# Slabs of the modulation product add up in PSUM rows of their own and are read out once per group

## The diff under test

The operand of the vectors gets zero columns on either side, and a slice of 20 columns is the stationary operand: it places the pair at rows 2j and 2j+1 of each column group, with j the number of the slab in its bank, and zeros elsewhere. All slabs of a bank in one group (slabs 0 to 18, then 19 to 23) are added into the same PSUM region. Each bank of each group is then copied by ScalarE once and summed by two products that have 20 columns. So 4 copies and 4 sums take the place of 24. The copies and sums stand in the token stage (behind unit g and at its end) and in the first two down stages of the second feed-forward layer; one slab moves from the token stage to the down stages.

```diff
@@ -30,7 +30,8 @@
 BIG = 1e30
 AREN = 31872
 MODS = LAYERS * 3 * D // SLAB
-MODS_EVEN = 20
+MODS_EVEN = 19
+MOD_COLS = 20
 NWF = 72 * (KT - 1) + P
 
 
...
@@ -161,11 +162,11 @@
                 split=True, apart=True, first=part == 0)
             add("down", {"it": 2, "ws": 2, "w8": 4, **full(0, 2, n=2), **free(0, 1, 2, 3, n=2)}, layer=f,
                 n=2 * n, step0=sum(PARTS[:part]), split=True, apart=True, final=part == len(PARTS) - 1,
-                mods=((2, 2, 1), (1, 0, 0))[f][part])
+                mods=((2, 2, 1), (2, 0, 0))[f][part])
         if f == 0:
             norm("H", "down", "mix1_norm", mods=2)
             units(["u", "q", "k"], at="H", era="odd", split=True, first=True, mods=3)
-            tok(["g", "v"], era="odd", split=True, final=True, mods=2)
+            tok(["g", "v"], era="odd", split=True, final=True, mods=1)
             add("sgu", {**full(0, 1, 2, 3), **free(0, 1, 2, 3)})
             jobs = [dict(n=4 * t + qb, t=t, qb=qb, nk=P * (qb + 1), last=qb == 3) for t in range(4) for qb in range(4)]
             add("fox", {**full(0, 2, n=8), **free(0, 2, n=8), **full(4, n=16), **free(4, n=16), **full(7, n=4),
...
@@ -289,7 +290,8 @@
     MFWD, MBWD = MASKS[:, 0, :], MASKS[:, 1, :]
     MODP = MASKS[:, :, :].rearrange("p a b -> p (a b)")
     EPSC = sb("EPSC", [P, 2])
-    SC = sb("SC", [P, KT, 2])
+    SCW = sb("SCW", [P, (KT + 1) * MOD_COLS - 2])
+    SC = SCW[:, MOD_COLS - 2:].rearrange("p (a b) -> p a b", b=MOD_COLS)[:, :, 0:2]
     MODT = sb("MODT", [P, LAYERS, 24, 2])
     MG = sb("MG", [P, KT, 2])
     LAM = sb("LAM", [P, LAYERS, 8])
...
@@ -618,6 +620,12 @@
 
         return XC[:, :, :] if i % 2 == 0 else H[:, :, T:TA]
 
+    def mod_rows(i):
+
+        group = int(i >= MODS_EVEN)
+        first = MODS_EVEN if group else 0
+        return group, (i - first) // 2, i - first < 2
+
     def pe_mod(pe, st, n, done=0):
 
         for i in range(st["mod"] + done, st["mod"] + done + n):
...
@@ -625,45 +633,44 @@
                 pe.wait_ge(sem("sc_ready"), 1)
                 pe.wait_ge(sem("mod_zero"), 1)
             pe.wait_ge(mod_loaded[i % 2], 16 * (i // 2 + 1))
-            wait(pe, sem("mod_out"), i - 1)
+            _, j, opens = mod_rows(i)
             for half in range(2):
                 for g in range(4):
                     k = 4 * half + g
-                    mm = pe.matmul(PS[32 * g:32 * g + 2, 4 + i % 2, 0:SLAB], SC[:, k, :], mod_slab(i)[:, k, :],
-                                   start=half == 0, stop=half == 1, skip_group_check=True)
+                    c = (k + 1) * MOD_COLS - 2 - 2 * j
+                    mm = pe.matmul(PS[32 * g:32 * g + MOD_COLS, 4 + i % 2, 0:SLAB], SCW[:, c:c + MOD_COLS],
+                                   mod_slab(i)[:, k, :], start=opens and half == 0, stop=half == 1,
+                                   skip_group_check=True)
             mm.then_inc(mod_used, 1)
-            if i:
-                pe_mod_sum(pe, i - 1)
-
-    def pe_mod_sum(pe, i):
-
-        pe.wait_ge(sem("mod_out"), i + 1)
-        ones = PC[:, PCOL["mod_sum"]:PCOL["mod_sum"] + 2]
+
+    def pe_mod_sum(pe, odd, turn):
+
+        pe.wait_ge(sem("mod_out"), turn + 1)
         for m in range(2):
-            c = SLAB + 4 * i + 2 * m
-            mm = pe.matmul(PS[:, 4 + i % 2, c:c + 2], MODP[:, m * P:(m + 1) * P], ones, start=True,
-                           stop=True, skip_group_check=True)
+            c = SLAB + MOD_COLS * m
+            mm = pe.matmul(PS[:, 4 + odd, c:c + MOD_COLS], MODP[:, m * P:(m + 1) * P],
+                           PC[:, PCOL["mod_sum"]:PCOL["mod_sum"] + MOD_COLS], start=True, stop=True,
+                           skip_group_check=True)
         mm.then_inc(sem("mod_summed"), 1)
 
-    def act_mod(act, st, n, done=0):
-
-        for i in range(st["mod"] + done, st["mod"] + done + n):
-            act.wait_ge(mod_used, i + 1)
-            wait(act, sem("mod_summed"), i)
-            act.activation(MODP[:, :], PS[:, 4 + i % 2, 0:SLAB], ACT.Copy).then_inc(sem("mod_out"), 1)
-
-    def dve_mod_save(dve, i0, i1):
-
-        dve.wait_ge(sem("mod_summed"), i1)
-        dve.wait_ge(sem("mod_out"), min(i1 + 1, MODS))
-        flat = MODT[:, :, :, :].rearrange("p a b c -> p (a b c)")
+    def act_mod_out(act, odd, turn, used):
+
+        act.wait_ge(mod_used, used)
+        wait(act, sem("mod_summed"), turn)
+        act.activation(MODP[:, :], PS[:, 4 + odd, 0:SLAB], ACT.Copy).then_inc(sem("mod_out"), 1)
+
+    def dve_mod_save(dve, group):
+
+        dve.wait_ge(sem("mod_summed"), 2 * (group + 1))
+        i0, i1 = ((0, MODS_EVEN), (MODS_EVEN, MODS))[group]
         for odd in range(2):
             a0, a1 = (i0 + 1 - odd) // 2, (i1 + 1 - odd) // 2
 
             def slabs_of(v):
-                return v.rearrange("p (a b c) -> p a b c", b=2, c=4)[:, a0:a1, odd, :]
-
-            dve.tensor_tensor(slabs_of(flat), slabs_of(PS[:, 4 + odd, SLAB:SLAB + 4 * MODS]),
+                return v.rearrange("p (a b m c) -> p a b m c", b=2, m=2, c=2)[:, a0:a1, odd, :, :]
+
+            new = PS[:, 4 + odd, SLAB:SLAB + 2 * MOD_COLS].rearrange("p (m a c) -> p a m c", m=2, c=2)
+            dve.tensor_tensor(slabs_of(MODT[:, :, :, :].rearrange("p a b c -> p (a b c)")), new[:, 0:a1 - a0, :, :],
                               slabs_of(PC[:, PCOL["b_mod"]:PCOL["b_mod"] + 4 * MODS]),
                               ALU.add).then_inc(sem("mod_saved"), 1)
 
...
@@ -808,6 +815,8 @@
                     if st.evs[u] == "bv" and 0 <= 6 * s + t - 1 < 6:
                         pe_key_turn(pe, st, 6 * s + t - 1)
             pe_mod(pe, st, int(u < st.mods), u)
+            if st.mods:
+                pe_mod_sum(pe, 1 - u, u)
 
     def pe_lru(pe, st):
 
...
@@ -885,7 +894,7 @@
 
     def pe_down(pe, st):
         if takes_ctx(st):
-            pe_mod_sum(pe, MODS - 1)
+            pe_mod_sum(pe, 1, 3)
         pe_mod(pe, st, min(st.mods, 1))
         ready = st["hid"] - st.n + 1
 
...
@@ -911,6 +920,8 @@
         if takes_ctx(st):
             pe_ctxsum(pe, st)
         pe_mod(pe, st, max(st.mods - 1, 0), 1)
+        if st["mod"] + st.mods == MODS and st.mods:
+            pe_mod_sum(pe, 0, 2)
         pe_split_unit(pe, st, 1, tile_of(HIDH), tile_of(HIDL), (hid_lo, ready), kb=st.n)
 
     def pe_ctxsum(pe, st):
...
@@ -1398,11 +1408,11 @@
             act.activation(RST[:, T:2 * T], PS[:, 6, :], ACT.Ln, bias=EPSC[:, 0:1], scale=1.0 / D).then_inc(freed[6], 1)
             act.wait_ge(freed[6], st["free", 6] + 1)
             act.activation(RST[:, T:2 * T], RST[:, T:2 * T], ACT.Exp, scale=-0.5).then_inc(rstd_ready, 1)
-        act_mod(act, st, max(st.mods - 1, 0), 1)
         if st.src == "load":
             act.wait_ge(loaded, 16)
             c0 = PCOL["c"]
-            act.activation(SC[:, :, :].rearrange("p a b -> p (a b)"), PC[:, c0:c0 + 16],
+            act.wait_ge(sem("mod_zero"), 1)
+            act.activation(SC, PC[:, c0:c0 + 16].rearrange("p (a b) -> p a b", b=2),
                            ACT.Silu).then_inc(sem("sc_ready"), 1)
 
     def act_ctx_hi(act, ly):
...
@@ -1566,13 +1575,13 @@
             if go_split(st, u):
                 act_split(act, st, u + 1, 1)
             if u < min(st.mods, 1):
-                act_mod(act, st, 1, u)
+                act_mod_out(act, 1, 0, MODS_EVEN - 1)
         if st.evs[0] == "g":
             for t in range(4):
                 act.wait_ge(sem("sgu_ms"), t + 1)
                 own.link(act.activation(GMS[:, t, :], GMS[:, t, :], ACT.Ln, bias=EPSC[:, 0:1], scale=1.0 / 64))
                 act.activation(GMS[:, t, :], GMS[:, t, :], ACT.Exp, scale=-0.5).then_inc(sem("sgu_rs"), 1)
-            act_mod(act, st, st.mods - 1, 1)
+            act_mod_out(act, 0, 1, MODS_EVEN)
 
     def wait_tok(eng, st, u, t):
         if t == st.nt - 1:
...
@@ -1653,14 +1662,15 @@
                                ARENA[:, bass.ds(i * (2 * T) + (KT + m) * T, T)], ACT.Copy).then_inc(hid_hi, 1)
 
     def act_down(act, own, st):
-        act_mod(act, st, min(st.mods, 1))
+        if st["mod"] + st.mods == MODS and st.mods:
+            act_mod_out(act, 0, 2, MODS - 1)
         if takes_ctx(st):
+            act_mod_out(act, 1, 3, MODS)
             act_ctxsq(act)
         for u in range(2 - st.final):
             for s in range(2):
                 act_split(act, st, u + 1, s)
             if u == 0:
-                act_mod(act, st, max(st.mods - 1, 0), 1)
                 if takes_ctx(st):
                     act_ctxsum(act, own)
 
...
@@ -3061,7 +3071,8 @@
     @block.vector
     def _(dve):
         own = Own(dve, sem("dve_step"))
-        dve.memset(PS[:, 4:6, 0:SLAB], 0.0).then_inc(sem("mod_zero"), 1)
+        dve.memset(PS[:, 4:6, 0:SLAB], 0.0)
+        dve.memset(SCW[:, :], 0.0).then_inc(sem("mod_zero"), 1)
         for st in stages:
             if st.kind in VECTOR:
                 VECTOR[st.kind](dve, own, st)
```

(11 more changed lines are left out.)

## The computation

```python
sc, scc = jax.nn.silu(c), jax.nn.silu(c_ctx)
for l in range(2):
    # w_mod[l]: 1024 x 3072
    shift, scale, gate = jnp.split(sc @ w_mod[l] + b_mod[l], 3, axis=-1)
    shift_c, scale_c, gate_c = jnp.split(scc @ w_mod[l] + b_mod[l], 3, axis=-1)
    h = rms_norm(x, norm_g[l]) * (1 + scale[:, None]) + shift[:, None]
    ...
```

## Where the time went without the edit

| What | Number |
| --- | --- |
| median of 3 runs | 3017.97 us (3014.79 to 3019.57) |
| profiled execution | 3016.16 us, span of its records 3014.5 us |
| TensorE busy | 2930.7 us, 97% of the span |
| products of the slabs (L632) | 384 matmuls of 128x256, 16 a slab; 80 to 85 ns for the load of 128x2 weights |
| sums of the slabs (L644) | 96 matmul records of 128x2, 4 a slab; median 190 ns for the load of 128x128 weights |
| copies of the slabs (L653) | 24 on ScalarE, 0.36 to 0.38 us in the stretches read |

### Profiler output for the unedited kernel

The page is one execution under the profiler, slowest core; times in us unless marked ns, Lnnn a source line. Parts: engine busy times, 40 slices in busy tenths (PEclk is TensorE's granted clock), DMA queues, the critical chain, the costliest instruction groups (busy, mean ns, idle before and its releaser), DMA issues.

```text
span 3014.5 us, 38698 instructions
## 1 busy us (share of the span) xinstructions
PE 2930.7 (97%) x15566; PEld 2419.8 (80%) x15566; DVE 1493.9 (50%) x2132; ACT 1152.7 (38%) x1828; POOL 162.7 (5%) x237
## 2 busy tenths in 40 slices
PE   9999999999999999999999899999999999999998
PEld 7878888787788887877888788868887788888677
DVE  5655445545464557366252533263355735353454
ACT  5444333525352344145233431163232643241352
POOL 1000000110000000100000400100001000210100
PEclk9999999999999999999999999999999999999999
DMA  5343232331322222211111311311113022221322
GB/s 183 125 154 109 100 126 87 134 127 41 126 98 98 98 91 70 85 48 32 49 57 64 84 63 56 107 52 63 56 63 103 17 80 79 98 98 63 118 75 84
DMA packets 45965, 260.94 MB, mean 87 GB/s; under 512 B 6840, under 2 KB 6848, under 8 KB 22016
## 3 DMA queue, kind: packets, MB, share of 16 engines
q1 hardware_dynamic: 30528, 204.30, 19.3%
q0 software_dynamic: 15296, 54.64, 5.7%
HBM read 250.44 MB, written 4.28 MB: 84 GB/s over the span
## 4 chain that ended last, share of the span: by engine, by line
PE 88%; DVE 7%; ACT 2%; DMA 1%; issue 1%; POOL 1%; DVEq 0%; SPq 0%; ACTq 0%; POOLq 0%
PE PS L858 14%; PE PS L859 14%; PE PS L860 14%; PE PS L835 7%; PE PS L837 7%; PE PS L836 7%; PE PS L796 3%; PE PS L798 3%; PE PS L797 3%; PE PS L1039 2%; DVE SMALL L2457 2%; PE PS L598 1%; PE PS L600 1%; PE PS L599 1%; PE PS L632 1%
## 5 line engine op out<-in xcount | busy, mean ns | idle before, releaser
L858 PE MATMUL PS<-HHX,WHX 128*128 128x512 f32 (+1 forms) x1440 | 504.3, 350 | 1.3 <-DVE WLX L2311 1.2
L859 PE MATMUL PS<-HL,WHX 128*128 128x512 f32 (+1 forms) x1440 | 503.7, 350 | 0.0
L1612 ACT ACTIVATE WHX<-W 128x2048 fp32r<-128x2048 f32 (+1 forms) x102 | 174.7, 1713 | 557.4 <-DMA W<-in_w 372.5
L860 PE MATMUL PS<-HHX,WLX 128*128 128x512 f32 (+1 forms) x1008 | 350.5, 348 | 0.0
L2311 DVE TENSOR_TENSOR WLX<-W,WHX 128x2048 fp32r<-128x2048 f32 x60 | 138.3, 2305 | 344.0 <-ACT WHX L1612 343.9
L858 PEld LDWEIGHTS PS<-HHX,WHX 128*128 128x128 f32 x1440 | 273.0, 190 | 39.3 <-DVE WLX L2311 2.1
L859 PEld LDWEIGHTS PS<-HL,WHX 128*128 128x128 f32 x1440 | 272.9, 190 | 35.0
L835 PE MATMUL PS<-HH,WH 128*128 128x512 f32 x672 | 261.5, 389 | 0.0
L836 PE MATMUL PS<-HL,WH 128*128 128x512 f32 x672 | 261.4, 389 | 0.0
L837 PE MATMUL PS<-HH,WL 128*128 128x512 f32 x672 | 261.4, 389 | 0.0
L2311 DVE TENSOR_TENSOR WL<-W,WH 128x2048 fp32r<-128x2048 f32 x68 | 155.6, 2289 | 178.2 <-ACT WH L1612 178.2
(11 more groups left out here) (539 smaller groups left out, 5901.1 us busy)
## 6 DMA issues: line engine op xcount, KB each, us to landing
W<-in_w SPq DMA_DIRECT2D x172, 1024.0 KB, 4.8
XC<-in_wm POOLq DMA_DIRECT2D x12, 1024.0 KB, 5.1
H<-in_wm POOLq DMA_DIRECT2D x12, 1024.0 KB, 5.9
W<-in_wb SPq DMA_DIRECT2D x24, 512.0 KB, 3.3
W<-in_w SPq DMA_DIRECT2D x8, 768.0 KB, 4.0
ARENA<-ARENA POOLq DMA_DIRECT2D x32, 128.0 KB, 2.0
ARENA<-mrow POOLq DMA_DIRECT2D x12, 256.0 KB, 4.1
PR<-in_nbias POOLq DMA_DIRECT2D x12, 256.0 KB, 3.1
```

Of the source, the lines that this page charges most:

```text
L858: pe.matmul(dst, wh[:, s, c], hi[:, k, t0:t1], start=k == 0, stop=False)
L859: pe.matmul(dst, wh[:, s, c], lo[:, k, t0:t1], start=False, stop=False)
L860: mm = pe.matmul(dst, wl[:, s, c], hi[:, k, t0:t1], start=False, stop=k == kb - 1)
L1612: act.activation(dst[:, s, 0:n], W[:, s, 0:n], ACT.Copy).then_inc(wh_ready[s], 1)
```

## Forecast, written ahead of the run

TensorE, busy for 97% of the span, was taken to bound the kernel. Waits of 11.8 us less 6.9 won made 4.9 slower; with 2 for loads and 1 for the clock it predicted 3025 us, range 3017 to 3032.

## Measured

Run time stayed within half a per cent, up by 0.35%.

The changed kernel took 3027.21 us (median of 10 runs, 3024.47 to 3032.96), the kernel before beside it 3018.77 us (10 runs, 3014.79 to 3025.57). The ratio is 1.0035, with a 95% interval from 1.0025 to 1.0045: slower, by 7.5 to 13.6 us.

The account below looks back on a forecast made before the run.

Parts of the forecast that it names:

- two new waits: TensorE waits for late ScalarE copies: 6.9 us behind unit g, some 4.9 us at the second down stage, 11.8 us lost.
- the sums taken away: 20 of 24 sums go from TensorE: 14 at 0.47 us give 6.6 us, those behind norms perhaps 0.3.
- the clock behind the waits: At the two pauses of TensorE: 1 us lost in case the granted clock falls there.
- The loads of 20 columns: TensorE loads 20 columns in place of 2: an estimated 2 us lost, as the loads are largely hidden.
- the six behind norms: Six dropped sums behind norms, where TensorE starts on ScalarE's tile: hardly 0.1 us to win there, perhaps 0.3 for the norms.

## Looking back

### Why the prediction was right

The prediction said 3025 us, slower by two new waits that outweigh the sums taken away; 3027.2 us were measured, and that is the mechanism. One term, the clock behind the waits, was far too small, and it is partly luck that the number came so near.

**Main cause.** The change put two copies late in ScalarE's program, and TensorE, which bounds the kernel, waits for them: 6.10 us behind unit g and 4.68 us at the second down stage, 10.8 us in all. With both copies moved earlier in ScalarE's program and nothing else altered, the kernel took 3010.25 us in place of 3027.21, which is below the kernel before (3018.18 beside it).

**The waits.** They were predicted as 6.9 and 4.9 us from the places that the copies' neighbours have in ScalarE's program, and measured 6.1 and 4.7. Both were seen by asking, for each copy that TensorE now has to wait for, what stands ahead of it in ScalarE's program: the split of weights that are still under way, and the last tile of the stage.

**The lower clock, the term that was mis-sized.** The prediction put 1 us on it, and by the steps of the products it cost 5.1. After the pause behind unit g the sum took 0.87 us to the next product, where it takes 0.47 when the wait is filled with other products, and the next 11 products took 4.70 us in place of 2.60: 2.5 us in all. At the second down stage it was again 0.4 and (4.82 - 2.60), 2.6 us. Behind the pauses the products are 0.43 us apart, nearly twice the 0.23 at full clock: the clock is at the lower of its two levels, 1.2 GHz against 2.4. With the same waits filled with products that nobody reads, the granted clock stayed at 1.00 at both places and the kernel took 3022.68 us, 4.5 less. The Trainium skill, TensorE: Matmul & The Clock Gate, in its section What's actually happening, says that idleness throttles this engine to half and that activity releases it; the trace agrees, with 0.50 of full granted from 1042 to 1046 us.

**The loads of 20 columns, mis-sized the other way.** The prediction put 2 us on them. A load grew from 84 to 100 ns, but the step from a slab's start to the product behind it stayed: 40.86 to 41.84 us before, 41.25 to 42.24 after, 0.98 and 0.99 us. For the 18 slabs outside the norms that is 0.2 us. The Trainium skill, TensorE: Matmul & The Clock Gate, in its section LDWEIGHTS (loading the stationary operand), has a load grow by 1 / 1.2 ns a column, 15 ns for 18 columns as an estimate; the 16 ns agree, and that they are hidden is read from the slab's step.

**The gain.** The prediction put 6.9 us on the sums that go: 14 outside the norms at 0.47 us, and hardly anything for the six behind norms. Outside the norms one was worth 0.45 us: from a slab's start to the product behind it TensorE took 1.44 us with the sum and 0.99 without. 14 of them are 6.3 us. Behind each of the three norms the step from the first slab to the next product stayed at 3.05 us: TensorE now waits 1.1 us there for ScalarE's tile, and those sums were worth nothing. With the waits gone the whole change gains 5.1 us by the ratio (2.4 to 8.1), 7.9 by the medians.

**The sum.** 10.8 of waits and 5.1 of clock, less 6.3 of sums saved, makes 9.6 us slower, against 8.4 by the medians and 10.6 by the ratio. The profile closes as well: where the first block ends, TensorE is 13.6 us later than before (1191.32 in place of 1177.73), and 9.6, the 0.4 us by which the first slab began later, and 3.5 us of an attention stage that ran longer in this execution make 13.5. The prediction's terms, 11.8 + 2 + 1 - 6.9, make 7.9, and 3025 stands 7 above the 3018 before. That this came near is luck in part: the clock was put 4.1 us too low and the gain 0.6 too high, against some 2 us too much for the loads and 1 for the waits.

### What to carry to other kernels

When several small steps are gathered into one, the handshake is what to place: look at where the producer's instruction stands in its engine's program and what it waits for there, not at when its data are ready. Here both copies had their data long before, and moving two calls in ScalarE's program turned 8 us of loss into a gain. A pause of the engine that bounds the kernel costs more than its length: here 4.7 and 6.1 us of waiting cost 7.3 and 8.6 with the clock.

### What the runs showed of the hardware

The clock fell behind pauses far shorter than the 4.7 and 6.1 us too, but not in each execution. At the end of the first attention stage (before the change at 748 to 757 us) TensorE pauses 0.45 to 1.11 us at a time, four times in a row. There the granted clock of the profiled execution fell to 0.50 from 757 to 763 us before, and from 755 to 767 us after. With both copies moved it didn't fall, with one copy moved it was 0.50 once more, and with the waits filled a window from 755 to 765 us shows 0.83. One window of 10 us for each of the other four kernels, first before (0.82, the mean of both levels), then after, with both copies moved, and with the copy behind unit g moved alone:

```profile
750.00:760.00 10.00, 7.53 (x47) 6.52 (x46) 2.74 (x8) 2.98 (x4) 0.00 (x0) 0.82 0.00 0
...
755.00:765.00 10.00, 8.44 (x37) 7.67 (x37) 1.85 (x5) 1.02 (x1) 0.00 (x0) 0.50 0.00 0
...
745.00:755.00 10.00, 8.44 (x56) 7.35 (x56) 2.64 (x6) 1.68 (x3) 0.00 (x0) 1.00 0.00 0
...
745.00:755.00 10.00, 8.43 (x39) 7.84 (x39) 1.25 (x4) 1.23 (x2) 0.00 (x0) 0.50 0.00 0
```

This stage grew by 3.5 us in the profiled execution after: its first product was 2.5 us later than before (703.1 in place of 700.6), the first product of the next stage 6.0 later (764.02 in place of 758.04). That is part of why the two profiled executions lie further apart than the medians. What decides in which execution the clock falls there wasn't tried. A single pause of 1.12 us behind a norm left it at 1.00 (after, from 812 to 818 us).

The mean granted clock of the changed kernel is 0.0036 lower than that of the kernel before (0.9904 and 0.9940), which is some 11 us of full clock; the two stretches behind the waits account for 6.8 of it in the profiled execution, part of that while TensorE waits. Where the rest lies in the other executions stays open.
